# Causal convolution on ScalarE and GpSimd, and prompt attention with its heads overlapped by one

## What was changed

The convolution leaves VectorE. For each of the twelve channel groups ScalarE makes three shifted products into tiles and scales the source in place, and GpSimd adds the three tiles one after another; the sample columns are done on GpSimd at the start. The tiles have two sets, so group c waits for the sum of group c-2. The head loop is written out: the next head's key and value turns, scores, maxima and exponents are put between the present head's turns and value products, with two buffers for queries, keys, values, probabilities and statistics. Keys and values are turned straight out of PRJ, without the copies KS, VS and SELH. The functions that have only new names or a buffer index are left out below.

```diff
-        KT, VT = (t[:, 0:SEQ].rearrange("p (n d) -> p n d", n=NBLK) for t in (TA, TB))
-        PROB = new("PROB", [P, NBLK, SEQ], area="fp")
+        QS = [new(f"QS{n}", [P, SEQ], area="fp") for n in range(2)]
+        KT1, VT1 = (new(n, [P, NBLK, P], area="fp") for n in ("KT1", "VT1"))
+        KT, VT = ([t[:, 0:SEQ].rearrange("p (n d) -> p n d", n=NBLK), t1] for t, t1 in ((TA, KT1[:, :, :]), (TB, VT1[:, :, :])))
+        prob_at = cursor["proj"] - 2 * 4 * KD * TOK + 4 * FOX_HEADS * TOK
+        PROB = [new("PROB0", [P, NBLK, SEQ], area="fp"), at("PROB1", [P, NBLK, SEQ], prob_at)]
         PTR = new("PTR", [P, 2, NBLK, P], area="fp")
-        STAT = new("STAT", [P, NBLK, 4], area="fp")
+        STAT = [new(f"STAT{n}", [P, NBLK, 4], area="fp") for n in range(2)]
+        CSUM, CTAP = (new(n, [P, CONV_CH, DEC], area="fp") for n in ("CSUM", "CTAP"))
...
-            with sp.Fori(0, FOX_HEADS) as h:
+            for h in range(FOX_HEADS):
                 for m in range(2):
                     load_keys(sp, 1, m, N_PAGES * (EARLY + m) + KBATCH * h, 4 * EARLY + 2 * h + m)
-                await_step(sp, fp_act, "ktok", h)
-                sp.dma_start(fk_prompt[0, 0].rearrange("(n p) h d -> p n h d", p=P)[:, :, bass.ds(h, 1), :]
-                             .rearrange("p n a d -> p n (a d)"), KT).then_inc(fk_stored, 16)
-                await_step(sp, fp_dve, "vtok", h)
-                sp.dma_start(fv_prompt[0, 0].rearrange("(n p) h d -> p n h d", p=P)[:, :, bass.ds(h, 1), :]
-                             .rearrange("p n a d -> p n (a d)"), VT).then_inc(fv_stored, 16)
+                await_step(sp, fa_act, "ktok", h)
+                sp.dma_start(fk_prompt[0, 0].rearrange("(n p) h d -> p n h d", p=P)[:, :, h, :], KT[h % 2]).then_inc(fk_stored, 16)
+                await_step(sp, fa_dve, "vtok", h)
+                sp.dma_start(fv_prompt[0, 0].rearrange("(n p) h d -> p n h d", p=P)[:, :, h, :], VT[h % 2]).then_inc(fv_stored, 16)
...
-                def convolve(j):
-
-
-                    c, tile = 3 * h + j, (SQ, SSQ, TH)[j]
-                    source = PRJ[:, bass.ds(c + AB_CONV, 1), :].rearrange("p a t -> p (a t)")
-
-                    def tap(w):
-                        return PAR[:, bass.ds(c + PAR_CONV + CONV_CH * w, 1)]
-
-                    cv_dve.done(dve.memset(tile[:, 0:CONV_W - 1], 0.0), "z")
-                    for s in range(CONV_W - 1, 0, -1):
-                        k = CONV_W - 1 - s
-                        prev = PREV[:, bass.ds(c, 1), :, k:k + 1].rearrange("p a b w -> p (a b w)")
-                        if k == 0:
-                            cv_dve.done(dve.tensor_scalar(tile[:, s:SEQ], source[:, 0:SEQ - s], tap(k), None, ALU.mult), f"p{s}")
-                            cv_dve.done(dve.tensor_scalar(tile[:, SEQ:TOK], prev, tap(k), None, ALU.mult), f"s{k}")
-                            continue
-                        await_step(dve, cv_dve, f"s{k - 1}", c)
-                        cv_dve.done(dve.scalar_tensor_tensor(out=tile[:, s:SEQ], in0=source[:, 0:SEQ - s], scalar=tap(k),
-                                                             in1=tile[:, s:SEQ], op0=ALU.mult, op1=ALU.add), f"p{s}")
-                        cv_dve.done(dve.scalar_tensor_tensor(out=tile[:, SEQ:TOK], in0=prev, scalar=tap(k),
-                                                             in1=tile[:, SEQ:TOK], op0=ALU.mult, op1=ALU.add), f"s{k}")
-                    await_step(dve, cv_dve, f"s{CONV_W - 2}", c)
-                    cv_dve.done(dve.scalar_tensor_tensor(out=source, in0=source, scalar=tap(CONV_W - 1), in1=tile[:, :],
-                                                         op0=ALU.mult, op1=ALU.add), "w3")
...
+            def convolve(c):
+                pool.wait_ge(cv_tap, c + 1)
+                for shift in range(1, CONV_W):
+                    if shift > 1:
+                        await_step(pool, cv_pool, f"add{shift - 1}", c)
+                    out = PRJ[:, AB_CONV + c, shift:SEQ]
+                    cv_pool.done(pool.tensor_tensor(out, out, CONV_TILES[c % 2][shift - 1][:, shift:SEQ], ALU.add), f"add{shift}")
...
+            convolve_samples()
+            for c in range(CONV_CH):
+                convolve(c)
             split_phase("ab_out", KD, KD // 2, 2)
...
+            def fox_tokens(h):
+                for chunk, name in ((AB_K, "ktok"), (AB_V, "vtok")):
+                    if name == "vtok":
+                        await_step(pe, fa_act, "ktok", h)
+                    elif h > 0:
+                        await_step(pe, fa_dve, "vtok", h - 1)
+                    for n in range(NBLK):
+                        ins = pe.transpose(bank(6)[:, n * P:(n + 1) * P], PRJ[:, chunk + h, n * P:(n + 1) * P], IDENT[:, :])
+                    fa_pe.done(ins, name)
...
+            fox_tokens(0)
+            for q in range(NBLK):
+                score(0, q)
+            for h in range(FOX_HEADS):
+                if h + 1 < FOX_HEADS:
+                    fox_tokens(h + 1)
                 for q in range(NBLK):
+                    fox_turn(h, q)
+                    if h + 1 < FOX_HEADS:
+                        score(h + 1, q)
+                    fox_values(h, q)
...
+            def fox_query(h):
+                if h >= 2:
+                    await_step(act, fa_pe, "score3", h - 2)
+                fa_act.done(act.activation(QS[h % 2][:, :], PRJ[:, AB_Q + h, 0:SEQ], ACT.Copy, scale=SCALE), "q")
+
+            def fox_keys(h):
+                await_step(act, fa_pe, "ktok", h)
+                if h >= 2:
+                    act.wait_ge(fk_stored, 16 * h + 16)
+                fa_act.done(act.activation(KT[h % 2].rearrange("p n d -> p (n d)"), bank(6), ACT.Copy), "ktok")
...
+            def exponent(h, q):
+                await_step(act, fa_dve, f"neg{q}", h)
+                fa_act.done(act.activation(PROB[h % 2][:, q, 0:(q + 1) * P], bank(SCORE_BANK[q], (q + 1) * P), ACT.Exp,
+                                           bias=STAT[h % 2][:, q, 1:2], accum_out=STAT[h % 2][:, q, 2:3]), f"exp{q}")
...
+            def conv_taps(c):
+                source = PRJ[:, AB_CONV + c, :]
+                if c == 0:
+                    act.wait_ge(fs_dve.sem, fs_dve.value("addlater"))
+                    act.wait_ge(gp_pe.sem, gp_pe.value("tails"))
+                if c >= 2:
+                    await_step(act, cv_pool, "add3", c - 2)
+                for shift in range(1, CONV_W):
+                    tap = PAR_CONV + CONV_CH * (CONV_W - 1 - shift) + c
+                    ins = act.activation(CONV_TILES[c % 2][shift - 1][:, shift:SEQ], source[:, 0:SEQ - shift], ACT.Copy, scale=PAR[:, tap:tap + 1])
+                ins.then_inc(cv_shifted, 1)
+                act.wait_ge(cv_shifted, c + 1)
+                tap = PAR_CONV + CONV_CH * (CONV_W - 1) + c
+                act.activation(source[:, 0:SEQ], source[:, 0:SEQ], ACT.Copy, scale=PAR[:, tap:tap + 1]).then_inc(cv_tap, 1)
+
+            fox_query(0)
+            fox_keys(0)
+            for q in range(NBLK):
+                exponent(0, q)
+            conv_taps(0)
+            conv_taps(1)
+            for h in range(FOX_HEADS):
+                if h + 1 < FOX_HEADS:
+                    fox_query(h + 1)
+                    fox_keys(h + 1)
                 for q in range(NBLK):
+                    fox_turned(h, q)
+                    if h + 1 < FOX_HEADS:
+                        exponent(h + 1, q)
+                    if 2 + 3 * h + q < CONV_CH and q < NBLK - 1:
+                        conv_taps(2 + 3 * h + q)
+                await_step(act, fb_pe, "pv3", h)
+                fb_act.done(act.activation(MOH[:, h, 0:SEQ], bank(4), ACT.Copy), "hi")
...
+            def fox_value_tokens(h):
+                await_step(dve, fa_pe, "vtok", h)
+                if h >= 2:
+                    await_step(dve, fb_pe, "pv3", h - 2)
+                    dve.wait_ge(fv_stored, 16 * h + 16)
+                fa_dve.done(dve.tensor_copy(VT[h % 2].rearrange("p n d -> p (n d)"), bank(6)), "vtok")
...
+            fox_value_tokens(0)
+            for q in range(NBLK):
+                row_max(0, q)
+            for h in range(FOX_HEADS):
                 for q in range(NBLK):
+                    normalize(h, q)
+                later = h + 1 < FOX_HEADS
+                if later:
+                    fox_value_tokens(h + 1)
+                    row_max(h + 1, 0)
+                keys(h, 0)
+                if later:
+                    row_max(h + 1, 1)
+                    row_max(h + 1, 2)
+                keys(h, 1)
+                if later:
+                    row_max(h + 1, 3)
+                await_step(dve, fb_act, "hi", h)
+                fb_dve.done(dve.tensor_tensor(MOL[:, h, 0:SEQ], bank(4), MOH[:, h, 0:SEQ].bitcast(F32), ALU.subtract), "lo")
```

(142 more changed lines are left out.)

1 line of the change is left out of this document (removed).

## What the kernel has to compute

```python
def causal_conv(u, prev, w):              # 1536 channels, CONV_W = 4
    L = u.shape[1]
    full = jnp.concatenate([prev.astype(u.dtype), u], axis=1)
    out = full[:, 0:L] * w[0]
    for i in range(1, CONV_W):
        out = out + full[:, i:i + L] * w[i]
    return out, full[:, L:]

def fox_prompt(q, k, v, logf):            # 4 heads of 128, blocks of 128 queries
    ...
    def block(args):
        qi, ci, bi = args
        s = jnp.einsum('bqhd,bkhd->bhqk', qi, k).astype(jnp.float32) * scale
        s = s + ci[..., :, None] - cT[:, :, None, :]
        qpos = bi * Q_BLOCK + jnp.arange(Q_BLOCK)
        s = jnp.where(kpos[None, :] <= qpos[:, None], s, -jnp.inf)
        p = jax.nn.softmax(s, axis=-1).astype(v.dtype)
        return jnp.einsum('bhqk,bkhd->bqhd', p, v)

# gdn_mix: the convolution's output, after silu, gives q, k and v of the linear attention
c, conv_new = causal_conv(conv_in, conv_prev, conv_w)
c = jax.nn.silu(c)
```

## Where the time went without the edit

| what | value |
|---|---|
| profiled execution, its own time | 2764.56 us |
| its span | 2762.0 us |
| PE busy | 2573.4 us (93%) |
| DVE busy | 1396.5 us (51%) |
| ACT busy | 537.8 us (19%) |
| POOL busy | 1647.5 us (60%) |
| one head: its copy to TB on DVE to that of the next | 650.94 to 676.47, 25.53 us |
| issue to landing of the store out<-TA (a head's keys) | 3.3 us, median of 4 |

### One profiled run, no edit

How to read it: one execution, slowest core, us unless ns; L and a number is a source line. 1 busy time by engine, 2 the same in 40 slices (tenths; PEclk the granted TensorE clock), 3 DMA queues, 4 the chain that set the end, 5 groups by cost and what they waited for, 6 DMA issues and landing times.

```text
span 2762.0 us, 53974 instructions
## 1 busy us (share of the span) xinstructions
PE 2573.4 (93%) x20173; PEld 2449.3 (89%) x20173; DVE 1396.5 (51%) x1462; ACT 537.8 (19%) x767; POOL 1647.5 (60%) x687
## 2 busy tenths in 40 slices
PE   7999998986588889999999999999999989999997
PEld 7999997975355669999999999999899889999997
DVE  4444337988655336444334444346557553444433
ACT  3222011012311102222102221012222221222101
POOL 5777776960000007777777777775455547777773
PEclk9999999996699959999999999999999999999998
DMA  4333335854456412333332333323333333333331
GB/s 119 92 92 98 95 77 147 245 169 118 126 142 177 125 49 84 92 91 91 96 110 85 90 91 103 89 82 102 111 91 112 111 96 90 91 91 91 96 93 62
DMA packets 472366, 290.94 MB, mean 105 GB/s; under 512 B 32785, under 2 KB 438411, under 8 KB 472270
## 3 DMA queue, kind: packets, MB, share of 16 engines
q1 hardware_dynamic: 419958, 244.22, 30.7%
q10 hardware_dynamic: 52320, 45.47, 5.7%
HBM read 273.50 MB, written 16.23 MB: 105 GB/s over the span
## 4 chain that ended last, share of the span: by engine, by line
PE 75%; DVE 10%; issue 5%; POOL 3%; ACT 2%; DMA 2%; DVEq 1%; ACTq 0%; SPq 0%; POOLq 0%
PE ACC L735 63%; PE ACC L950 4%; POOL WLO L682 2%; DMA RAW<-in_ab_w_in 1%; POOL WHI L679 1%; PE ACC L964 1%; DVE TB L2020 1%; DVE PROD L1576 1%; DVE TB L1922 1%; PE ACC L1127 1%; DVE SSR L1939 1%; ACT T L1360 1%; PE ACC L1039 1%; PE ACC L943 1%; PE ACC L1023 0%
## 5 line engine op out<-in xcount | busy, mean ns | idle before, releaser
L679 POOL TENSOR_TENSOR WHI<-RAW,ZERO 128x1024 fp32r<-128x1024 f32 (+1 forms) x341 | 693.3, 2033 | 1029.3 <-PE ACC L735 647.0
L682 POOL TENSOR_TENSOR WLO<-RAW,WHI 128x1024 fp32r<-128x1024 f32 (+1 forms) x341 | 954.7, 2800 | 48.1
L735 PE MATMUL ACC<-XH,WHI 128*128 128x260 f32 x4032 | 822.3, 285 | 10.1 <-POOL WLO L682 5.9
L735 PE MATMUL ACC<-XH,WLO 128*128 128x260 f32 x4032 | 812.9, 283 | 0.0
L735 PE MATMUL ACC<-XL,WHI 128*128 128x260 f32 x4032 | 811.5, 283 | 0.0
L735 PEld LDWEIGHTS ACC<-XH,WHI 128*128 128x128 f32 x4032 | 624.1, 189 | 29.4 <-issue 17.2
L735 PEld LDWEIGHTS ACC<-XH,WLO 128*128 128x128 f32 x4032 | 622.1, 189 | 0.0
L735 PEld LDWEIGHTS ACC<-XL,WHI 128*128 128x128 f32 x4032 | 621.0, 189 | 0.0
L735 PE MATMUL ACC<-HH,WHI 128*128 128x260 f32 x1408 | 284.1, 283 | 1.1 <-POOL WLO L682 1.1
L735 PE MATMUL ACC<-HH,WLO 128*128 128x260 f32 x1408 | 283.1, 282 | 0.0
L735 PE MATMUL ACC<-HL,WHI 128*128 128x260 f32 x1408 | 282.5, 282 | 0.0
(11 more groups left out here) (393 smaller groups left out, 2503.7 us busy)
## 6 DMA issues: line engine op xcount, KB each, us to landing
RAW<-in_ffn_w_gu SPq DMA_DIRECT2D x176, 512.0 KB, 3.8
RAW<-in_ffn_w_down SPq DMA_DIRECT2D x64, 704.0 KB, 4.6
VPAGES<-in_cache_fox_v SPq DMA_DIRECT2D x128, 256.0 KB, 2.9
KPAGES<-in_cache_fox_k ACTq DMA_DIRECT2D x96, 256.0 KB, 3.2
RAW<-in_c_w_in SPq DMA_DIRECT2D x48, 512.0 KB, 3.8
RAW<-in_ab_w_in SPq DMA_DIRECT2D x28, 512.0 KB, 4.3
KPAGES<-in_cache_fox_k SPq DMA_DIRECT2D x32, 256.0 KB, 2.9
SSR<-in_state_ret_S ACTq DMA_DIRECT2D x8, 1024.0 KB, 5.4
```

The source lines that it names most:

```text
L679: pool.tensor_tensor(WHI[:, slot, 0:nk, :], RAW[:, slot, 0:nk, :], ZERO[:, :].broadcast_to([P, nk, P]), ALU.add).then_inc(hi_split, 1)
L682: pool.tensor_tensor(WLO[:, slot, 0:nk, :], RAW[:, slot, 0:nk, :], WHI[:, slot, 0:nk, :].bitcast(F32), ALU.subtract).then_inc(split, 1)
L735: ins = pe.matmul(ACC[acc][:, n, 0:HALF], w[:, slot, k, :], a[:, k0 + k, n * HALF:(n + 1) * HALF], start=first and opens, stop=final and c ...
```

## A guess before measuring

VectorE was taken to bound the head loop; of up to 42 us, taps, sums and stores left 10 to 12 (about 99 us against 109), giving 2750 us, range 2735 to 2763.

## Measured

Run time stayed within half a per cent, down by 0.46%.

The changed kernel takes 2753.68 us (median of 20 runs, 2744.48 to 2763.41) against 2767.0 us for the kernel before (median of 20 runs beside it, 2757.52 to 2776.58). The ratio is 0.9954, with a 95% interval of 0.9942 to 0.9965: some 13 us or 0.5% faster. The profiled execution of the changed kernel took 2754.17 us, with a span of 2752.2 us.

What follows compares the result with a forecast made beforehand.

Steps and rivals of the forecast that it cites:

- the 10 to 12 us of the forecast: Loop over the heads: forecast to get 10 to 12 us shorter, about 99 us against 109.
- VectorE bounds the stretch: Attention head loop: VectorE busy 23.57 of 25.50 us in a head, GpSimd idle, ScalarE working 7.17 us.
- 10.5 us of convolution a head: Each head: three convolutions of 3.5 us leave VectorE, so 25.5 us of a head would become 15.
- the 42 us that this could give: Loop of 109 us: upper limit of the gain from taking the convolutions off VectorE, most of it not expected.
- taps on ScalarE, sums on GpSimd and stores hold the heads: Head loop: three reasons why most of the up to 42 us would not come through.
- The sum said 99 us against 109: Loop: some 31 us for the start, 23 to 24 each for heads 1 and 2, 21 behind head 2's last product.
- The taps of two groups ahead of head 1's keys cost 5 us: ScalarE's program order: two groups of taps, 5 us, stand ahead of head 1's keys; taps make 7.5 us a head.
- GpSimd slows each key product from 2.28 to 3.25 us: Key products on VectorE beside GpSimd's sums: 3.25 us and not 2.28, giving back 2 us a head.
- a little: Normalization on VectorE beside GpSimd's sums: a small further loss, given no number.
- A sum was put at 1.9 us: GpSimd's sum over about 512 columns: half of 3.8 us, making 5.7 us a group and 17 a head, just hidden.
- Both head 2 and head 3 wait 9.7 us behind a key product for the stores: Heads 2 and 3: stores issue behind 6 us of page loads, plus 3.3 us to landing; next turns begin 9.7 us after.
- The rest of the kernel stays as it is: Everything outside the changed stretch: no change in time expected.

## Review

### Why the prediction was right, and what it sized wrongly

The prediction was 2750 us in a range of 2735 to 2763. The kernel takes 2753.68 us, 0.46% below the kernel before by the ratio; within 0.5% was given 0.54. The interval of the ratio (0.9942 to 0.9965) reaches over that border, so the runs do not tell whether the gain is above 0.5% or below. That the time came so close is in part luck: the loop gave more than the 10 to 12 us of the forecast, and the rest of the kernel, which was to stay as it was, gave some of it back.

**The main cause.** The kernel is faster because VectorE, which was full in every attention head (23.57 of 25.50 us), lost three convolutions a head, and because the next head's copies and maxima were at hand to follow. The loop over the heads (from the copy RTS on VectorE to the end of the last MOL, in one profiled execution of each kernel) fell from 117.7 to 102.5 us. Some 1.2 us of that are products of TensorE ahead of the first head, which ran at a granted clock of 0.66 and not 0.50; from behind them to the same end it is 112.0 and 98.1 us, called the heads here. Neither half does it alone: with the heads overlapped and the convolution left on VectorE the loop took 114.7 us, with the convolution moved and the heads one after another 114.5 us, and neither of the two is measurably faster than the kernel before (ratios 1.0013 and 1.0). The halves give 3.1 and 3.2 us, and together 15.2; in the heads, 1.8 and 3.0, and together 13.9. With the overlap alone VectorE stays full (22.32 of 25.50 us in a head). With the move alone it is idle for 23.4 us in front of a result that waits for ScalarE's taps. Both of these kernels also leave out the copies KS, VS and SELH and do the sample columns on GpSimd, so these small parts of the change are within the two figures and not measured apart. TensorE's clock may have a share in what only both together give. With the convolution moved and the heads one after another the granted clock was 0.63 in head 1 and 0.72 in head 2, with both halves 0.91 and 0.84, and in the first of these kernels head 1 took 2.4 us longer than head 2, all of it in turned values and scores that ran in part at the lower level. This share was not measured apart.

**VectorE bounds the stretch, and 10.5 us of convolution a head leave it: right.** Its busy time from 619 us to the end of the loop fell from 95.3 us (to 727.6) to 63.7 us (to 712.4). That is 31.6 us and not 42: GpSimd's sums gave 5.0 us back in products and normalizations, and the 3.5 us of a group, from start to start, hold pauses that were not busy time.

**Most of the 42 us that this could give does not come through, since taps on ScalarE, sums on GpSimd and stores hold the heads: right in direction, with parts of the wrong size.** The sum said 99 us against 109 for the stretch from 619 us; it became 93.4 against 108.6. Up to the end of head 0's last key product it took 28.7 us and not 31, head 1 24.2 and head 2 21.4 where 23 to 24 were put on each, and the part behind head 2's last product 19.1 and not 21. Leaving the convolution out altogether gave 89.5 us for the loop in place of 102.5, so taps and sums together cost 13.0 us, of which the taps are 8.6 and the sums 4.4 (98.1 us without the sums alone). The pass count was right: ScalarE was busy 13.0 us in a head with the taps and 5.5 without, 7.5 us as forecast.

**The taps of two groups ahead of head 1's keys cost 5 us: a place where one wait was taken for its cause.** The taps took 5.2 us there, and VectorE is idle 6.2 us. Moving those taps behind the keys did not shorten the loop (103.5 us; the heads 97.9 in place of 98.1). ScalarE's passes follow one another either way: the turned block, and with it the scores behind it in TensorE's order, then came late, and VectorE waited 6.2 us in front of a maximum, with ScalarE itself waiting 2.9 us for GpSimd's sums. So what these taps cost is not saved by this other place. Where the 8.6 us of all taps would cost least was not tested.

**GpSimd slows each key product from 2.28 to 3.25 us, 2 us a head: too high.** The eight products took 2.62 us on average in the loop, so 2.7 us in all and not 8. The normalizations, on which "a little" was put, lost nearly as much, 2.3 us in all. The 3.25 us came from the projection, where GpSimd works without pause; here it works 52 of 93 us. A sum was put at 1.9 us, half of a pass of that stretch, and measured 1.27 us when no product ran beside it, so the sums of a head fill 11.4 us and not 17.

**Both head 2 and head 3 wait 9.7 us behind a key product for the stores: wrong for one, and worth little for the other.** Head 2's keys found the earlier store landed. For head 3 ScalarE waited 3.4 us for the store of head 2's keys, and VectorE 2.1 us behind it. The step assumed 6 us of page loads ahead of the store; from the end of the product at 671.9 us to the store's issue at 676.4 it was 4.4 us. With the stores issued ahead of those loads the waits went, and the loop took 102.2 us in place of 102.5. The heads alone took 96.6 in place of 98.1 us, so the waits were worth some 1.5 us; for the rest, scores and taps kept the engines waiting.

**The rest of the kernel stays as it is: not quite.** The loop gave 15.2 us, the time 13.3 us (2767.0 less 2753.68), and the two profiled spans differ by only 9.8. In the profiled execution 5.6 us were lost again behind the loop, for the most part to TensorE's clock, as the last section shows.

### What to carry to other kernels

Taking work off a full engine and overlapping iterations can each be worth nothing and be worth much together: the first makes idle time, the second has the work that fills it. Judge the pair, and if one alone measures nothing, don't drop it before trying both. When an engine's longest wait goes, ask which other chain ends just behind it; here two waits of 6.2 and 3.4 us were removed one at a time, and the stretch of the heads became 0.2 and 1.5 us shorter. Compare such stretches from a point that nothing ahead of the change moves: here 1 us of clock ahead of the heads was as large as these effects. And work moved to a third engine stands in its program order, where it was the larger cost here (8.6 of 13.0 us), and price the products beside GpSimd by how long GpSimd really works there.

### What the runs showed of the hardware

**VectorE's products and GpSimd's sums exclude each other, instruction by instruction.** The timeline of the changed kernel, both engines:

```profile
668.52 1.27 POOL L714 TENSOR_TENSOR PRJ<-PRJ,SQ 128x511 f32<-128x511 f32 x1 [1.25 <-ACT PRJ L1371]
...
668.55 3.39 DVE L1648 TENSOR_TENSOR PROD<-KPAGES,QBR 128x2048 f32<-128x2048 f32 x1
...
669.87 3.19 POOL L714 TENSOR_TENSOR PRJ<-PRJ,SSQ 128x510 f32<-128x510 f32 x1
...
671.98 2.29 DVE L1651 TENSOR_REDUCE SC<-PROD 128x16 f32<-128x2048 f32 x1
...
673.14 1.27 POOL L714 TENSOR_TENSOR PRJ<-PRJ,TH 128x509 f32<-128x509 f32 x1
...
674.37 3.94 POOL L714 TENSOR_TENSOR PRJ<-PRJ,TAP 128x511 f32<-128x511 f32 x3
...
677.18 1.22 DVE L1742 TENSOR_SCALAR PROB<-PROB,STAT 128x128 f32<-128x128 f32 x1
```

The product starts 0.03 us behind a sum and lasts 3.39 us: 1.1 us more than the 2.28 us that it takes alone, close to the 1.2 us until the sum is done. The next sum is issued while the product runs and lasts 3.19 in place of 1.27 us: 1.9 us more, close to the 2.1 us until the product is done. The reduction (one SBUF input) takes 2.29 us with or without a sum beside it. One SBUF input is not enough to be spared, though: the normalization of a 128x128 block, from SBUF to SBUF, took 1.22 us beside the last of the next sums, and takes 0.29 alone. In the Trainium skill, "SBUF — State Buffer", section "Who interferes with whom", the port pair that the two engines share is a lock held for a whole instruction, not a split of bandwidth; the durations here agree. A sum of 511 columns takes GpSimd 1.27 us, where VectorE's own pass over 511 columns with two tensor inputs took 0.75 us in the kernel before, a factor of 1.7. The Trainium skill, "GPSIMD Engine Reference", section "Engine selection", puts this at about 2; the measured 1.7 is what holds here.

**In the profiled execution the clock took back part of the gain.** Windows of the same two parts around the start of the linear attention's second chunk, first before, then after:

```profile
813.00:823.00 10.00, 7.73 (x64) 6.32 (x64) 4.88 (x14) 4.83 (x9) 0.00 (x0) 1.00 0.39 107
826.00:838.00 12.00, 9.16 (x72) 6.62 (x72) 8.13 (x19) 1.20 (x2) 0.00 (x0) 1.00 0.57 155
```

```profile
802.00:812.00 10.00, 7.72 (x64) 6.31 (x65) 4.88 (x14) 4.82 (x9) 0.00 (x0) 1.00 0.34 101
815.00:827.00 12.00, 9.15 (x49) 6.82 (x49) 6.40 (x15) 1.19 (x2) 0.00 (x0) 0.72 0.39 108
```

The code is the same. In the first part TensorE was busy 7.73 of 10 us before and 7.72 after. In the second the granted clock stayed at 1.00 before and fell to 0.72 after, so to the lower of its two levels (1.2 GHz of 2.4) for part of the window. In the kernel after, a group of eight products took 2.07 us in it, and the same products one round later 1.16:

```profile
819.60 2.07 PE L994 MATMUL ACC<-T,XIT 128*128 128x128 f32 x8 [0.69 <-ACT T L1432]
...
826.70 1.16 PE L994 MATMUL ACC<-T,XIT 128*128 128x128 f32 x8 [0.69 <-ACT T L1432]
```

By the chain of waits a chunk takes 32.63 us from its first XI to its VNEW, and 35.45 with such a fall in it, 2.8 us more. After the change three of the four chunks had one. Before, one chunk had one, and another fall lay between two chunks (17.06 us from a VNEW to the next XI, where the others have 15.4). From the first XI to VSUM the chunks took 184.7 us before and 188.7 after, 4.0 of the 5.6 us; 1.3 more lie ahead of the chunks, where among others the products that sum the squares of queries and keys took 9.72 us in place of 8.82. In the six experiments one chunk had a fall (overlap alone, move alone, convolution left out), or two (sums left out, taps later), or three (stores first). Whether the falls belong to the change or to the one execution that was profiled, these runs do not show; in the medians the time fell by 13.3 us, so less was lost there than in the profiled executions. Why it comes in one chunk and not in the next stays open.
